# Toeplitz copies moved from GpSimd to ScalarE, and the last tile's end rewritten in three column pieces

## The chip, the cores and the metric

The kernel runs on the eight cores of one Trainium2 chip. Every core runs the same program on its own share of the batch; the cores don't talk to each other. A core has five engines with queues of their own: TensorE (PE, matrix products), VectorE (DVE), ScalarE (ACT), GpSimd (POOL) and SyncE (SP, which here only issues DMA transfers). They meet through semaphores. The metric is the device time of the slowest core in microseconds.

## The reference

One layer of a decoder, for eight prompts of 2048 tokens and for 128 short sequences of 8 tokens that carry states:

```
h  = rms_norm(x, norm1_g) * (1 + sc1) + sh1            # sh, sc, gt: from silu(c) @ w_ada
q, k, v, g, u, gate_r, gate_s = split(h @ w_in)
ret = rms_normalize(retention(rotary(q), rotary(k), v)) * silu(g)
ssm = gelu(s5(u));  ssm = ssm * sigmoid(ssm @ w_glu)   # s5: diagonal state-space scan
x  = x + gt1 * ((sigmoid(gate_r) * (ret @ w_br) + sigmoid(gate_s) * (ssm @ w_bs)) @ w_out)
h2 = rms_norm(x, norm2_g) * (1 + sc2) + sh2
x  = x + gt2 * (square(relu(h2 @ w_up)) @ w_down)
y  = rms_norm(x, norm_f_g)
```

with D = 1024, four retention heads of 128, 32 state-space groups of 16 channels and 64 states, and 4096 hidden columns in the MLP. The last line is rms_norm(x, g) = x / sqrt(mean(x*x) + 1e-6) * g. Outputs are y and the new states.

## The kernel before

A core has 2048 + 128 rows, that is 17 tiles (`NT`) of 128 tokens; tile 8 (`PD`) is the one with the decode sequences. There are three passes. Pass 1 (until about 355 us) runs over the tiles: normalise x, transpose, multiply by w_in, rotate q and k, retention; and beside it the state-space branch. Pass 2 joins the branches and makes x1 and the input of the MLP. Pass 3 is the MLP, in groups of four tiles and, as a last group, tile 16 alone.

The program is written as one list of instructions for each engine, in an order chosen by hand; `wait_ge` on a semaphore ties them together, and an engine that waits holds everything behind it.

**The state-space branch** works in chunks of 8 tokens. Inside a chunk it multiplies u by a 128x128 Toeplitz matrix for each group, `Toep`. Its entries are made early in the kernel, sent to HBM (`kdd`) and read back in shifted rows by eight loads into `Ttmp` (`load_toep` on SP, with the semaphore `d_toep`). They arrive in the order (l m) in each row and are needed in the order (m l); the permuting copies are made by `toep_1` on POOL in tile 8: four copies of 128x1024 elements in bf16, each of eight groups, from `Ttmp` to `Toep`, each counted on `t_Tp`. The reading step is 16 elements. `Toep` is first used by `out_S5(0)` on PE in tile 9, which waits for `t_Tp` 4. SP waits for the same count in tile 9 before it loads the decoder's state `SD`, for `decode_S5`.

**In a tile T of pass 1** the names that matter are these. PE: `front_1(T+1)` (L700, transposes of the next tile's normalised x, which wait for DVE's `front_xn`), `qk_1` (L726), `vg_1` (L745), `u_1` (L757), `gate_1` (L771) and `ret_1(T-1)` (L823, L839 for the decode tile), which waits for the mask product `Pm_1(T-1)`. DVE: `rot_1` (L1831 to L1835), `front_ms`, `Pm_1` (L1842), `gs_1` (L1846), `front_xn(T+2)` (L1804, 128x1024 f32 to bf16), `scan_S5` (L1920), `Rup_1` (L1858), `ms4_1(T-1)` (L1867, from the sums of squares), `retf_1` (L1874). ACT: `hT_1` (L1313, scale and shift behind the transposes), `qkT_1` (L1349), `front_sq` (L1308), `vb_1` (L1333, v out of PSUM), `tg_1` (L1340, tanh of g, which waits for POOL's rotation), `retT_1` (L1355), `uT_1` (L1362 or L1366, u out of PSUM), `ts_1` (L1379, tanh of a gate), `squares_1(T-1)` (L1393). POOL: `rot_1` (L2354 to L2359), `front_rs` (L2260), `rs4_1(T-1)` (L2365) and the copies (L2406). In tile 8 POOL's list stands so: rotation, row factor, a load of states (`R0b`), the four copies, `rs4_1`.

**The last tile of pass 3** (T = 16). `down_F` multiplies the hidden rows by w_down in two column halves of 512, into PSUM banks 6 and 7, with 32 products each. Behind each half DVE multiplies by the gate `gt2P` (L2239) and adds x1 (L2243), and ACT squares the result and sums it up (L1628). DVE adds the two sums (L2246) and makes the mean (L2248), POOL raises it to the power -1/2 (L2503), and DVE makes (x * factor) * norm_f_g for each half (L2252, one operation for both products). SP stores each half (L2822).

## Time and profile before

| | |
|---|---|
| median of 3 runs | 1066.79 us (1064.2 to 1119.83) |
| profiled execution | 1063.14 us, span of its slowest core 1061.6 us |
| spans of the eight cores | 1047.5 to 1061.6 us, granted TensorE clock 0.989 to 0.994 |
| PE, PE weight load | busy 974.7 and 604.8 us |
| DVE, ACT, POOL | busy 536.4, 390.9 and 298.5 us |

The profile is of core 1, the slowest. Times in it count from the span's start. A row of the timeline gives start, duration, engine, line and operation, and in brackets how long the engine had been idle before and which work released it. The granted clock is a share of TensorE's full 2.4 GHz; its lower level, 1.2 GHz, shows as 0.50.

### The profile page before, as it was taken

To read this page: it belongs to the slowest core of one execution; us is meant where nothing else is said; L and a number is where in the kernel's file an instruction comes from. 1 tells how busy PE (TensorE), PEld (TensorE's weight loads), DVE (VectorE), ACT (ScalarE), POOL (GpSimd) and SP (SyncE) were. 2 spreads that over 40 slices of the span, in tenths; PEclk is the share of its full clock that TensorE was granted. 3 is DMA by queue.
4 is the path that set the end of the run, shared out by engine and by line. 5 is a ranking of instruction groups with operands and counts; after the bars stand their busy time and mean duration, and the time that the engine had idled before them with its cause. 6 is when DMAs were issued, how large, how long until landed. Compare 5 with 4: busy or idle time off the path is not lost.

```text
span 1061.6 us, 25710 instructions; the slowest of 8 cores (1047.5 to 1061.6 us)
## 1 busy us (share of the span) xinstructions
PE 974.7 (92%) x9316; PEld 604.8 (57%) x9316; DVE 536.4 (51%) x1018; ACT 390.9 (37%) x870; POOL 298.5 (28%) x280
## 2 busy tenths in 40 slices
PE   0278999898999899999999999999999999999996
PEld 0135767576776787877786444444444444444463
DVE  4764556976688678975555221332233223321332
ACT  1317775564654435544354530033102310232011
POOL 1766884653454334433334100000000000000000
PEclk9999999998999999999999999999999999999998
DMA  9997879669594987959899993420233014300320
GB/s 168 182 177 184 169 170 182 167 113 184 132 178 116 199 160 182 248 158 228 225 250 191 224 185 86 141 78 1 81 101 116 1 61 139 99 1 30 101 85 35
DMA packets 124347, 146.72 MB, mean 138 GB/s; under 512 B 53560, under 2 KB 83000, under 8 KB 124224
## 3 DMA queue, kind: packets, MB, share of 16 engines
q1 hardware_dynamic: 86592, 89.11, 28.9%
q0 software_dynamic: 30720, 45.62, 28.2%
q10 hardware_dynamic: 6912, 10.36, 2.8%
q8 instruction: 77, 1.26, 0.5%
q14 instruction: 46, 0.38, 0.1%
HBM read 148.46 MB, written 42.21 MB: 180 GB/s over the span
## 4 chain that ended last, share of the span: by engine, by line
PE 80%; DMA 7%; DVE 5%; issue 4%; ACT 2%; POOL 2%; DVEq 0%; SPq 0%; POOLq 0%; ACTq 0%
PE PS L1219 21%; PE PS L1236 20%; PE PS L726 5%; PE PS L745 5%; PE PS L1055 4%; PE PS L771 4%; DMA arena<-w_in 4%; PE PS L1099 4%; PE PS L1252 3%; PE PS L757 2%; PE PS L1118 2%; PE PS L1141 2%; PE PS L1224 1%; DMA arena<-cols 1%; DMA tsd<-arena 1%
## 5 line engine op out<-in xcount | busy, mean ns | idle before, releaser
L1219 PE MATMUL PS<-arena 128*128 128x512 bf16 x1024 | 222.2, 379 | 0.5 <-DVE arena L2067 0.5
L1236 PE MATMUL PS<-arena 128*128 128x512 bf16 x960 | 209.6, 379 | 0.0
L1219 PEld LDWEIGHTS PS<-arena 128*128 128x128 bf16 x1024 | 100.0, 98 | 120.8 <-issue 0.7
L1236 PEld LDWEIGHTS PS<-arena 128*128 128x128 bf16 x960 | 93.3, 98 | 109.7
L2503 POOL TENSOR_TENSOR arena<-arena 128x1 f32<-128x1 f32 x17 | 9.3, 548 | 456.4 <-DVE arena L2205 430.1
L1598 ACT ACTIVATE arena<-PS 128x512 bf16<-128x512 f32 x136 | 80.1, 597 | 138.7 <-PE PS L1219 123.1
L2169 DVE TENSOR_TENSOR arena<-arena 128x512 bf16<-128x512 bf16 x136 | 57.3, 425 | 144.7 <-ACT arena L1598 144.4
L1313 ACT ACTIVATE arena<-PS,arena 128x128 bf16<-128x128 bf16 x256 | 92.9, 471 | 49.7 <-PE PS L700 31.7
L1604 ACT ACTIVATE arena<-arena 128x1024 bf16<-128x1024 f32 x16 | 16.9, 1056 | 222.2 <-DVE arena L2201 222.2
L2198 DVE TENSOR_TENSOR arena<-PS,arena 128x1024 f32<-128x1024 f32 x16 | 19.6, 1225 | 122.0 <-PE PS L1236 99.5
L726 PE MATMUL PS<-arena 128*128 128x512 bf16 x272 | 64.7, 393 | 10.7 <-DMA arena<-w_in 8.9
L1055 PE MATMUL PS<-arena 128*128 128x128 bf16 x1088 | 64.3, 219 | 4.7 <-issue 4.2
L2456 POOL TENSOR_TENSOR arena<-arena 128x1024 f32<-128x1024 f32 x17 | 44.3, 2609 | 83.6 <-DVE arena L2067 77.7
L1055 PEld LDWEIGHTS PS<-arena 128*128 128x128 bf16 x1088 | 61.4, 98 | 5.9 <-issue 5.7
L745 PE MATMUL PS<-arena 128*128 128x512 bf16 x272 | 61.6, 379 | 0.0
L700 PE MATMUL PS<-arena 128*128 128x128 bf16 x272 | 22.6, 231 | 42.4 <-DVE arena L1804 42.2
L1099 PE MATMUL PS<-arena 128*128 128x512 bf16 x272 | 61.3, 379 | 0.1
L771 PE MATMUL PS<-arena 128*128 128x128 bf16 x896 | 57.6, 225 | 2.2 <-issue 2.2
L2270 POOL TENSOR_TENSOR arena<-arena 128x16 f32<-128x16 f32 (+7 forms) x66 | 55.4, 839 | 8.5 <-POOL arena L2270 0.2
L771 PEld LDWEIGHTS PS<-arena 128*128 128x128 bf16 x896 | 53.6, 101 | 2.6 <-issue 2.3
L726 PEld LDWEIGHTS PS<-arena 128*128 128x128 bf16 x272 | 26.6, 101 | 41.7 <-issue 15.4
L1804 DVE TENSOR_SCALAR arena<-arena 128x1024 bf16<-128x1024 f32 x34 | 37.5, 1102 | 16.2 <-POOL arena L2260 15.9
(198 smaller groups left out, 1430.3 us busy)
## 6 DMA issues: line engine op xcount, KB each, us to landing
arena<-xin SPq DMA_DIRECT2D x34, 512.0 KB, 9.0
x1d<-arena SPq DMA_DIRECT2D x17, 512.0 KB, 7.6
arena<-x1d SPq DMA_DIRECT2D x17, 512.0 KB, 4.8
arena<-w_in POOLq DMA_DIRECT2D x4, 2048.0 KB, 38.6
arena<-w_ada POOLq DMA_DIRECT2D x8, 1024.0 KB, 14.0
arena<-w_up POOLq DMA_DIRECT2D x8, 1024.0 KB, 16.7
arena<-w_down POOLq DMA_DIRECT2D x4, 2048.0 KB, 52.6
yout<-arena SPq DMA_DIRECT2D x16, 512.0 KB, 3.0
```

Source lines behind the costliest of these rows:

```text
L726: ins = e.matmul(bank(j), lhsT=hT[:, k, :], rhs=wQK[:, k, j * 512:(j + 1) * 512], start=k == 0, stop=k == 7)
L745: ins = e.matmul(bank(2 + j), lhsT=hT[:, k, :], rhs=wVG[:, k, j * 512:(j + 1) * 512], start=k == 0, stop=k == 7)
L771: ins = e.matmul(bank(b)[:, mi * 128:(mi + 1) * 128], lhsT=wGs[:, k, m * 128:(m + 1) * 128], rhs=hT[:, k, :], start=k == 0, stop=k == 7)
L1055: ins = e.matmul(bank(hh)[:, mi * 128:(mi + 1) * 128], lhsT=wGr[:, k, m * 128:(m + 1) * 128], rhs=hT[:, k, :], start=k == 0, stop=k == 7)
L1099: ins = e.matmul(bank(out_bank(T) + hf), lhsT=mrg2[T % 2][:, k, :], rhs=wout[:, k, hf * 512:(hf + 1) * 512], start=k == 0, stop=k == 7)
L1219: ins = e.matmul(bank(2 + i % 4), lhsT=wup[pos // 4][:, k, pos % 4 * 128:(pos % 4 + 1) * 128], rhs=hTq[:, :, k, :], start=k == 0, stop=k == 7)
L1236: ins = e.matmul(bank(b + hf), lhsT=hid_of(g, j, f), rhs=wdn(f)[:, hf * 512:(hf + 1) * 512], start=n == 0 and f % 8 == 0, stop=n == 3 and ...
L1313: ins = e.activation(out=dst[:, k, :], in_=bankbf(b)[:, k * 128:(k + 1) * 128], func=AF.Identity, scale=scale_[:, k, 0:1], bias=shift_[:, ...
L1598: e.activation(out=rl2[i % 2], in_=bank(2 + i % 4), func=AF.Relu).then_inc(f_rl, 1)
L2169: e.tensor_tensor(out=hidc[pos], in0=rl2[i % 2], in1=rl2[i % 2], op=MUL).then_inc(f_hid, 1)
L2270: done(e.tensor_tensor(out=o, in0=a, in1=b, op=op))
L2456: e.tensor_tensor(out=x2[n % 2], in0=battn, in1=x2[n % 2], op=ADD).then_inc(p_x1, 1)
```

## The change

Three things are done.

1. The four Toeplitz copies leave POOL's list and go into ACT's. The first stands at the end of tile 7, the second in tile 8 behind the copy of u, the third in tile 8 behind the tanh of the gate's first half and before the squares, the last in tile 9 behind the copy of v. Each waits for the eight loads of `Ttmp` and for the transposed state weights.
2. The last tile's product with w_down is made in three column pieces, 0 to 511, 512 to 767 and 768 to 1023, into banks 6, 7 and 0, by a function of its own, `down_last`. Gate, sum and square follow for each piece.
3. The product with norm_f_g no longer waits for the row factor. DVE makes x * norm_f_g for columns 0 to 511 before it adds up the sums, and for columns 512 to 1023 behind the mean, while POOL makes the factor. Then DVE scales the first half and ACT the second, and SP stores each.

On ACT, around tile 8 (names: `PS` is PSUM, `arena` is SBUF; L1379 is the gate's tanh, L1313 and L1349 the transposed input and the copy of q and k, L1393 the squares). Before:

```order
L1383 DMA tsd<-arena 128x1024
L1313 ACTIVATE arena<-PS,arena 128x128 x8
L1349 COPY arena<-PS 128x1024
L1435 DMA hTd<-arena 128x1024
L1308 ACTIVATE arena<-arena 128x1024
L1333 CAST arena<-PS 128x512
L1340 ACTIVATE arena<-PS 128x512
L1355 COPY arena<-PS 128x512
L1362 CAST arena<-PS 128x512
L1439 DMA retd<-arena 128x512
L1379 ACTIVATE arena<-PS 128x512
L1393 ACTIVATE arena<-PS 128x128 x4
```

Now, where the copies are L1463 and the other lines have moved (L1401 for L1383, L1331 for L1313, L1397 for L1379, L1411 for L1393):

```order
L1401 DMA tsd<-arena 128x1024
L1463 COPY arena<-arena 128x1024
L1331 ACTIVATE arena<-PS,arena 128x128 x8
...
L1380 CAST arena<-PS 128x512
L1463 COPY arena<-arena 128x1024
L1457 DMA retd<-arena 128x512
L1397 ACTIVATE arena<-PS 128x512
L1463 COPY arena<-arena 128x1024
L1411 ACTIVATE arena<-PS 128x128 x4
...
L1351 CAST arena<-PS 128x512
L1463 COPY arena<-arena 128x1024
L1358 ACTIVATE arena<-PS 128x512
```

One copy now stands ahead of all of ACT's tile 8, two stand ahead of its squares, and one between v and tanh of g in tile 9.

On DVE, the end of the program, before:

```order
L2239 TENSOR_TENSOR arena<-PS,arena 128x512
L2243 TENSOR_TENSOR arena<-arena 128x512
L2239 TENSOR_TENSOR arena<-PS,arena 128x512
L2243 TENSOR_TENSOR arena<-arena 128x512
L2246 TENSOR_TENSOR arena<-arena 128x1
L2248 TENSOR_SCALAR arena<-arena 128x1
L2252 SCALAR_TENSOR_TENSOR arena<-arena 128x512 x2
```

Now:

```order
L2272 TENSOR_TENSOR arena<-PS,arena 128x512
L2276 TENSOR_TENSOR arena<-arena 128x512
L2272 TENSOR_TENSOR arena<-PS,arena 128x256
L2276 TENSOR_TENSOR arena<-arena 128x256
L2272 TENSOR_TENSOR arena<-PS,arena 128x256
L2276 TENSOR_TENSOR arena<-arena 128x256
L2278 TENSOR_TENSOR arena<-arena 128x512
L2281 TENSOR_TENSOR arena<-arena 128x1
L2283 TENSOR_TENSOR arena<-arena 128x1
L2285 TENSOR_SCALAR arena<-arena 128x1
L2286 TENSOR_TENSOR arena<-arena 128x512
L2288 TENSOR_SCALAR arena<-arena 128x512
```

Behind the last piece stand half-size gate and sum, one more small addition, and a product on each side of the mean; the work behind the row factor is one scaling in place of two products.

```diff
@@
...
         f_ss = t_dve
+        f_ya = t_exp
         d_y = sem("d_y")
@@
...
             return sum(1 for t in range(T + 1) if h2_at(t) == i)
+
+        LAST = ((0, 512, 6), (512, 768, 7), (768, 1024, 0))
 
@@
...
 
-                    if hf == 1 or T == NT - 1:
+                    if hf == 1:
                         ins.then_inc(f_dn, 1)
+
+            def down_last():
+                T = NT - 1
+                e.wait_ge(f_ga, T - 1)
+                for c0, c1, b in LAST:
+                    if b == 0:
+                        e.wait_ge(f_ga, T)
+                    for n, c in enumerate(F_ORDER):
+                        if c0 == 0:
+                            e.wait_ge(f_hid, 32 * 4 + (8 * c + 8) * up_banks(4) // 32)
+                        for f in range(8 * c, 8 * c + 8):
+                            ins = e.matmul(bank(b)[:, 0:c1 - c0], lhsT=hid_of(4, 0, f), rhs=wdn(f)[:, c0:c1], start=n == 0 and f % 8 == 0, stop=n == 3 and f % 8 == 7)
+                    ins.then_inc(f_dn, 1)
 
@@
...
                         state_dec(T)
-                    down_F(g, j)
+                        down_F(g, j)
+                    else:
+                        down_last()
 
@@
...
                 e.dma_start(out=retd[T], in_=retT2[T % 2].rearrange("p a b -> p (a b)")).then_inc(d_rts[T % 2], 16)
+
+            def toep_1(i):
+                e.wait_ge(d_toep, 128)
+                e.wait_ge(t_wst, 4)
+                g = slice(8 * i, 8 * i + 8)
+                e.copy(out=Toep[:, g, :].rearrange("p g (m l) -> p g m l", l=8), in_=Ttmp[:, g, :].rearrange("p g (l m) -> p g m l", l=8)).then_inc(t_Tp, 1)
 
@@
...
                 vb_1(T)
+                if T == 9:
+                    toep_1(3)
                 tg_1(T)
...
                 uT_1(T)
+                if T == 8:
+                    toep_1(1)
                 if T >= 2:
...
                     ts_1(T, 0)
+                if T == 8:
+                    toep_1(2)
                 if T >= 1 and T - 1 != PD:
@@
...
                     store_ts(T)
+                if T == 7:
+                    toep_1(0)
 
@@
...
             T = NT - 1
-            for hf in range(2):
-                c = slice(hf * 512, hf * 512 + 512)
-                e.wait_ge(f_x2, T + 1 + hf)
-                if hf == 0:
+            for i, (c0, c1, b) in enumerate(LAST):
+                e.wait_ge(f_x2, T + 1 + i)
+                if i == 0:
                     e.wait_ge(n_ms, 2 * NT + T)
-                e.activation(out=hbB[:, c], in_=x1q[:, c], func=AF.Square, accum_out=stat[:, 24 + 3 * hf:25 + 3 * hf]).then_inc(n_sq, 1)
+                e.activation(out=gt2P[:, c0:c1], in_=x1q[:, c0:c1], func=AF.Square, accum_out=stat[:, 29 + i:30 + i]).then_inc(n_sq, 1)
+            e.wait_ge(n_rs, 2 * NT + T + 1)
+            e.wait_ge(f_yo, T + 1)
+            e.activation(out=junkB[:, 512:1024], in_=junkB[:, 512:1024], func=AF.Copy, scale=stat[:, 26:27]).then_inc(f_ya, 1)
 
@@
...
             e.wait_ge(d_y, 16 * T)
-            for hf in range(2):
-                c = slice(hf * 512, hf * 512 + 512)
-                e.wait_ge(f_dn, T + 1 + hf)
-                e.tensor_tensor(out=junkB[:, c], in0=bank(down_bank(T) + hf), in1=gt2P[:, c], op=MUL).then_inc(f_ga, 1)
-                e.wait_ge(f_ga, T + 1 + hf)
-                if hf == 0:
+            for i, (c0, c1, b) in enumerate(LAST):
+                e.wait_ge(f_dn, T + 1 + i)
+                e.tensor_tensor(out=junkB[:, c0:c1], in0=bank(b)[:, 0:c1 - c0], in1=gt2P[:, c0:c1], op=MUL).then_inc(f_ga, 1)
+                e.wait_ge(f_ga, T + 1 + i)
+                if i == 0:
                     e.wait_ge(d_x1, 16 * (T + 1))
-                e.tensor_tensor(out=x1q[:, c], in0=junkB[:, c], in1=x1q[:, c], op=ADD).then_inc(f_x2, 1)
-            e.wait_ge(n_sq, 2 * NT + T + 2)
+                e.tensor_tensor(out=x1q[:, c0:c1], in0=junkB[:, c0:c1], in1=x1q[:, c0:c1], op=ADD).then_inc(f_x2, 1)
+            e.wait_ge(f_x2, T + 3)
+            e.tensor_tensor(out=junkB[:, 0:512], in0=x1q[:, 0:512], in1=gfb[:, 0:512], op=MUL).then_inc(f_ss, 1)
+            e.wait_ge(n_sq, 2 * NT + T + 3)
             e.wait_ge(n_rs, 2 * NT + T)
-            e.tensor_tensor(out=stat[:, 28:29], in0=stat[:, 24:25], in1=stat[:, 27:28], op=ADD).then_inc(f_ss, 1)
-            e.wait_ge(f_ss, N_WALL + 1)
-            e.tensor_scalar(out=stat[:, 25:26], in0=stat[:, 28:29], scalar1=1.0 / D, scalar2=EPS, op0=MUL, op1=ADD).then_inc(n_ms, 1)
+            e.tensor_tensor(out=stat[:, 28:29], in0=stat[:, 29:30], in1=stat[:, 30:31], op=ADD).then_inc(f_ss, 1)
+            e.wait_ge(f_ss, N_WALL + 2)
+            e.tensor_tensor(out=stat[:, 27:28], in0=stat[:, 28:29], in1=stat[:, 31:32], op=ADD).then_inc(f_ss, 1)
+            e.wait_ge(f_ss, N_WALL + 3)
+            e.tensor_scalar(out=stat[:, 25:26], in0=stat[:, 27:28], scalar1=1.0 / D, scalar2=EPS, op0=MUL, op1=ADD).then_inc(n_ms, 1)
+            e.tensor_tensor(out=junkB[:, 512:1024], in0=x1q[:, 512:1024], in1=gfb[:, 512:1024], op=MUL).then_inc(f_yo, 1)
             e.wait_ge(n_rs, 2 * NT + T + 1)
-            for hf in range(2):
-                c = slice(hf * 512, hf * 512 + 512)
-                e.scalar_tensor_tensor(out=junkB[:, c], in0=x1q[:, c], scalar=stat[:, 26:27], in1=gfb[:, c], op0=MUL, op1=MUL).then_inc(f_yo, 1)
+            e.tensor_scalar(out=junkB[:, 0:512], in0=junkB[:, 0:512], scalar1=stat[:, 26:27], scalar2=None, op0=MUL).then_inc(f_yo, 1)
 
@@
...
             assert steps[0] == N_POOL, steps
-            def toep_1():
-                e.wait_ge(d_toep, 128)
-                e.wait_ge(t_wst, 4)
-                for i in range(4):
-                    g = slice(8 * i, 8 * i + 8)
-                    e.tensor_copy(out=Toep[:, g, :].rearrange("p g (m l) -> p g m l", l=8), in_=Ttmp[:, g, :].rearrange("p g (l m) -> p g m l", l=8)).then_inc(t_Tp, 1)
-
             for T in range(3, NT):
@@
...
                     e.dma_start(out=R0b[:, s8].rearrange("p b h e -> p (b h e)"), in_=sret[:, s8].rearrange("p b c -> p (b c)"), max_dma_last_dim=4096).then_inc(d_R0b, 16)
-                if T == 8:
-                    toep_1()
                 if T == 14:
@@
...
                     else:
-                        for hf in range(2):
-                            c = slice(hf * 512, hf * 512 + 512)
-                            e.wait_ge(f_yo, T + 1 + hf)
-                            e.dma_start(out=yout[T][:, c], in_=junkB[:, c]).then_inc(d_y, 16)
+                        e.wait_ge(f_yo, T + 2)
+                        e.dma_start(out=yout[T][:, 0:512], in_=junkB[:, 0:512]).then_inc(d_y, 16)
+                        e.wait_ge(f_ya, 7)
+                        e.dma_start(out=yout[T][:, 512:1024], in_=junkB[:, 512:1024]).then_inc(d_y, 16)
                     if T == PD - 1:
```

## Rows read from the trace of the kernel before

**Rows 1.** Page, part 1: engine, busy us (share of the span), instructions.

```profile
PE 974.7 (92%) x9316; PEld 604.8 (57%) x9316; DVE 536.4 (51%) x1018; ACT 390.9 (37%) x870; POOL 298.5 (28%) x280
```

**Rows 2.** Timeline of PE, tiles 8 and 9: start, duration, line [idle before].

```profile
182.64 0.61 PE L700 MATMUL PS<-arena 128*128 128x128 bf16 x8
...
186.54 0.39 PE L784 MATMUL PS<-arena 128*128 128x128 bf16 x4
...
202.42 1.01 PE L700 MATMUL PS<-arena 128*128 128x128 bf16 x8 [4.53 <-DVE arena L1804]
...
207.80 0.39 PE L784 MATMUL PS<-arena 128*128 128x128 bf16 x4
...
217.27 0.22 PE L839 MATMUL PS<-arena 128*128 128x128 bf16 x1 [1.38 <-DVE arena L1842]
```

**Rows 3.** Windows: stretch, us, busy of PE, PEld, DVE, ACT, POOL, PEclk, DMA.

```profile
202.00:206.00 4.00, 3.58 (x16) 1.92 (x17) 3.37 (x8) 0.56 (x2) 0.42 (x1) 0.57 0.43 134
...
218.00:222.00 4.00, 4.00 (x127) 3.82 (x125) 2.02 (x5) 1.66 (x3) 0.00 (x0) 0.64 0.59 37
```

**Rows 4.** Line L1804, whole span: ns of one min/median/max, first and last start.

```profile
L1804 DVE TENSOR_SCALAR arena<-arena x34: 741/754/9102, 28.1 to 591.8; 128x1024 bf16<-128x1024 f32 x34
```

**Rows 5.** Timeline of DVE and POOL, tiles 8 to 10.

```profile
193.17 9.10 DVE L1804 TENSOR_SCALAR arena<-arena 128x1024 bf16<-128x1024 f32 x1
193.79 7.93 POOL L2406 COPY arena<-arena 128x1024 bf16<-128x1024 bf16 x4
...
205.22 0.15 DVE L1867 SCALAR_TENSOR_TENSOR arena<-arena 128x4 f32<-128x4 f32 x1
...
225.92 0.16 DVE L1867 SCALAR_TENSOR_TENSOR arena<-arena 128x4 f32<-128x4 f32 x1 [5.80 <-ACT arena L1393]
```

**Rows 6.** Groups of ACT by line and shape: busy us, mean ns | idle before.

```profile
L1349 ACT COPY arena<-PS 128x1024 bf16<-128x1024 bf16 x17 | 17.5, 1028 | 9.2 <-PE PS L786 7.9 <-issue 0.7 <-ACT arena L1379 0.6
...
L1513 ACT CAST arena<-arena 128x2048 bf16<-128x2048 f32 x2 | 7.5, 3764 | 0.0
```

**Rows 7.** Timeline of ACT, tiles 8 and 9.

```profile
184.45 2.90 ACT L1313 ACTIVATE arena<-PS,arena 128x128 bf16<-128x128 bf16 x8 [0.95 <-ACT arena L1379]
...
193.74 0.59 ACT L1362 CAST arena<-PS 128x512 bf16<-128x512 f32 x1 [1.04 <-PE PS L757]
...
196.09 0.28 ACT L1393 ACTIVATE arena<-PS 128x128 bf16<-128x128 f32 x1
...
197.01 0.22 ACT L1393 ACTIVATION_READ_ACCUMULATOR arena<-PS 128x1 f32 x1
...
214.74 0.60 ACT L1340 ACTIVATE arena<-PS 128x512 f32<-128x512 f32 x1 [2.18 <-POOL arena L2356]
```

**Rows 8.** Timeline of all engines, the end of the span.

```profile
1053.46 0.69 DVE L2239 TENSOR_TENSOR arena<-PS,arena 128x512 f32<-128x512 f32 x1 [5.35 <-PE PS L1236]
...
1055.93 0.16 DVE L2246 TENSOR_TENSOR arena<-arena 128x1 f32<-128x1 f32 x1 [0.99 <-ACT arena L1628]
...
1057.51 1.41 DVE L2252 SCALAR_TENSOR_TENSOR arena<-arena 128x512 f32<-128x512 f32 x2 [1.16 <-POOL arena L2503]
1058.34 0.99 SPq L2822 DMA_DIRECT2D yout<-arena  x2
```

**Rows 9.** Groups of DVE by line and shape.

```profile
L1835 DVE TENSOR_TENSOR arena<-PS,arena 128x256 f32<-128x256 f32 x34 | 14.0, 413 | 0.0
```

**Rows 10.** Line L596 at 589 to 590 us, the last quarter of w_down.

```profile
L596 POOL DMA_DIRECT2D arena<-w_down x1: 943/943/943, 589.2 to 589.2; - x1
DMA to landing us min/median/max: 59.0/59.0/59.0
```

**Rows 11.** Timeline of PE, first products with w_down.

```profile
640.25 20.88 PE L1252 MATMUL PS<-arena 128*128 128x512 bf16 x96
```

**Rows 12.** Line L2601, the last two of the eight loads of Ttmp.

```profile
L2601 SPq DMA_DIRECT2D arena<-kdd x2: 742/2060/3377, 164.8 to 165.6; - x2
DMA to landing us min/median/max: 11.4/12.2/13.0
```


## The prediction

> **What bounds the kernel now.** I read the page's engine shares first: TensorE (PE) is busy 92% of the span, every other engine about half or less [rows 1]. So an edit is worth what it takes from PE's idle time, its slow-clock time, or the stretch after PE's last matmul. Next I read PE's timeline around the moved copies. In tile 8 PE does its work without a hole, and then tile 9's first transposes wait 4.53 us for VectorE (DVE) at L1804, the normalised input of tile 10 [rows 2]. The two pairs of rows there also time one and the same piece of work, transposes plus the first product with w_in: 182.64 to 186.54 is 3.90 us in tile 8, 202.42 to 207.80 is 5.38 us in tile 9. The granted clock explains it: 0.57 of full speed in the 4 us from 202, that is mostly the lower level of 1.2 GHz, right after PE had stood idle [rows 3]. So the hole costs 4.53 + 1.48 = 6.0 us of PE, and a second wait of 1.38 us follows at 217.27, for DVE's mask product L1842 [rows 2].
>
> Why was DVE late? L1804 normally takes 0.75 us (median of 34); here it took 9.10 us, the longest of all [rows 4]. It started at 193.17, and the four Toeplitz copies on GpSimd (POOL) ran from 193.79 to 201.72; DVE ended 0.5 us behind them [rows 5]. DVE and POOL evidently cannot run these two together. The chain after it is DVE's own: scan, state update, L1867 at 205.22, a wait of 1.4 us for POOL's row factor of it, and then work without a gap to L1842, on which PE waits.
>
> **The change, part by part.**
>
> *Copies leave POOL.* L1804 falls to its median, 0.75 us: it ends at 193.9. PE's wait for it is gone, so PE goes from tile 8 to tile 9 at 197.9 (202.42 - 4.53). With the full clock it would reach the place of the second wait at 217.27 - 1.38 - 4.53 - 1.48 = 209.9. But what PE needs there is L1842, and that hangs on DVE's chain behind L1867, which needs ScalarE's (ACT) sums of squares. From L1867 at 205.22 to PE's start at 217.27 the distance is 12.05 us [rows 2, 5]; all of it hangs on L1867, and the change leaves it as it is. So the question is when L1867 can start, and this is set by the new copies.
>
> *Price of one copy on ACT.* The trace has no Toeplitz copy on ACT. Lower bound: L1349, as many bf16 elements read in a row, 1.03 us. Upper bound: L1513, which reads f32 with a stride of 16 elements in the same pattern and takes 3.76 us for 2048 elements, 1.88 us for 1024 [rows 6]; POOL's own 2.0 us is close to that [rows 5]. The Toeplitz copy also strides 16 elements, so I take 1.9 us.
> The Trainium skill (SBUF — State Buffer, the note on cachelines behind the port table) says that SBUF is read in lines of 16 bytes and that a stride of over 8 bf16 elements pays for each new line; by it the copy would be dear, as I take it, and where only the row count mattered it would be 1.03. Nothing here has yet shown it for bf16.
>
> *Where the copies stand.* The first stands at the end of tile 7, before the transposed input of tile 9. That ACT work starts at 184.45 now with 0.95 us idle before it [rows 7]; a copy from 183.5 to 185.4 pushes it by about 1 us. PE wants its result only in tile 9, at 197.9 or later; what comes behind it on ACT in tile 8 slides by the same 1 us and meets ACT's idle times of over 1 us between v, g and u (one of them 1.04 us [rows 7]). I cost it at nothing; without that cover it would be 1 us. The second stands behind the copy of u (ends 194.3): 194.3 to 196.2, which delays the tanh of the gate by some 0.6. The third stands right before the squares: tanh to 196.7, copy to 198.6. The squares (four with their read-outs, from 196.09 to the last one's end at 197.23 now [rows 7]) then run 198.6 to 199.7, and L1867 starts at about 199.9 in place of 205.22. **Gain at the place of the second wait: 5.3 us** (PE starts at 211.95, after waiting 2.0 us instead of 1.38). With copies of 1.03 us the squares would end at 198.3: gain 6.8 us. The fourth copy stands in tile 9 between the copy of v and the tanh of g. There ACT sits idle 2.18 us for POOL's rotation [rows 7], which covers 1.9 us. Behind its count (t_Tp) SP holds the load of the decoder's state, which waits for tile 9's rotation too, an event of the same moment. I estimate at most 1.5 us of delay; the DVE work that it feeds stands ahead of a wait of 5.80 us for ACT, at 225.92 [rows 5]: nothing.
>
> *The first slow clock* (1.48 us) lies on PE, not on the ACT/DVE chain, so it is already within the 5.3. The second dip (0.64 of full speed at 218 to 222 [rows 3]) again follows a wait, and a wait of 2 us stays: I count it as unchanged. If it went, up to 0.36 x 4 = 1.4 us more.
>
> *Last tile.* PE does 32 products of 512 columns plus 64 of 256 instead of 64 of 512; the columns are the same, so nothing; PE ends at 1053.4 as before. Behind it: gate product and sum over 256 columns cost 0.41 each (as L1835) instead of 0.69 [rows 8, 9]: -0.56. ACT's square falls from about 0.6 to 0.4, between its rows of 128 and 512 columns (0.28 and 0.60 [rows 7]): -0.2. DVE's new product of columns 0 to 511 with norm_f_g (0.69) runs beside that square and its read-out and ends some 0.1 later: +0.1. One more small addition, 0.16 [rows 8] and some 0.1 to hand on: +0.27. So POOL's power starts about 0.4 us earlier. Now the row factor lets DVE start at 1057.51 and two products of 0.75 follow, with an output load to HBM each, the second issued at 1059.0 [rows 8]. After it: half the row by DVE (0.45, from half the elements of L1804's 0.75) and half by ACT (0.6) side by side; SP issues the first at +0.6 and the second some 0.4 later: at +1.0 against +1.5, -0.5. **Tail: -0.9 us**, bounds 0.4 and 1.1.
> DVE's product of columns 512 to 1023 lies in the 1.2 us of the row factor. It reads two tensors in SBUF. The Trainium skill (SBUF — State Buffer, SBUF: two separate sides) calls the pair of ports of DVE and GpSimd an exclusive lock, also for a DVE operation with two SBUF inputs against a GpSimd one that reads SBUF. By it POOL's power would wait for that product, some 0.2 us, and the tail would give 0.7; with no such wait, 0.9. The trace shows only the other direction, L1804 waiting for POOL [rows 5].
>
> **Sum:** 5.3 + 0.9 = 6.2 us. The profiled execution took 1063.14 us (span 1061.6): 1063.14 - 6.2 = 1056.9. It lies 3.65 under the median of the runs (1066.79) and 1.1 under the lowest (1064.2): against these 1060.6 and 1058.0. I take **1058.5 us**, nearest the lowest run, since profile and lowest run agree within 0.1%.
>
> **Rivals.**
> - *All of PE's loss comes back.* Copies are cheap (1.03), DVE is no longer the bound, and the second dip goes too: 6.8 to 7.4, plus 1.4, plus 0.9 = 9.1 to 9.7 us, 1054 against the profile. For it: the idle time of ACT in tile 8. Against it: L1513's row.
> - *The early gain is lost downstream.* From 570 to 645 us the weights of the MLP are still in flight: the last quarter of w_down lands 59.0 us behind its issue at 589.2, at 648.2; PE takes it up two thirds into the 96 products from 640.25, at 654.2 [rows 10, 11], 6.0 us later. If that transfer stands where it is while PE comes 5.3 us earlier, it just fits; if HBM traffic of eight cores pushes it by a few us more, the gain shrinks to 1 to 3 us. For the gain: its issue is set off by the same chain that moves ahead. Time 1060 to 1063.
> - *Slower: the first copy waits for its data.* On ACT, at the end of tile 7, the copy waits for the eight loads of Ttmp, and everything of tile 8 stands behind it: the transposed input, q and k, v, tanh. POOL asked for them only at 193.8. The last landed at about 165.6 + 13.0 = 178.6 [rows 12], 4.9 us before 183.5. ACT has about 2 us of slack in front of PE. It decides from a landing 4.9 + 2 + 6.2 = 13 us later than seen; at 15 us the time is 2 us above before. Nothing in the trace has the loads that late, so little chance.
> - *The unhiding does not work:* L1804 stays long since other POOL work takes the copies' place. POOL has nothing else to do there until L1867 [rows 5]; small.
>
> **How the numbers follow.** Forecast (gain 4 to 8 us) 0.6; all comes back 0.15; lost downstream 0.2; slower 0.05. The range goes from the first rival less a little (1053) to the second against the median of the runs (1066.79 - 1.5, about 1065): 1053 to 1065. Two per cent of this time, about what a measurement of this kernel can tell from no change, is 21 us; none of the cases but a very late load reaches that: faster by over 2% 0.02, within 2% 0.95, slower 0.03.
>
> **What will show it.** L1804's longest near 193 us under 1.2 us instead of 9.10. No wait of PE for L1804 in tile 9, no half clock behind it. PE's wait for L1842 at about 212 of some 2 us. Toeplitz copies on ACT of 1.9 us (1.0 if I am wrong on the stride). From the last matmul's end to the span's end 8.2 us now, 7.3 after. The prediction falls if PE shows a new wait on ACT in tile 8 or 9, a new one on w_down near 650 us, or if the power on POOL starts later than 3 us behind PE's end.

## The result

Beside the kernel before, on one chip, the change took 1064.85 us (median of 20 runs) against 1068.08 (20 runs): ratio 0.9958, 95% interval 0.9938 to 0.9979, that is **4.5 us less** (2.2 to 6.6). The two medians lie only 3.2 us apart because they count all runs, while the ratio leaves out disturbed ones, in which the cores of one die or of both ran at a lower clock. Two later measurements on other chips gave 0.9952 (0.9923 to 0.9981) and 0.9950 (0.9922 to 0.9977), 5.1 and 5.3 us less.

The forecast was 1058.5 us, 8.3 under the median shown. The time came out 0.15 us inside the upper edge of the range. The gain is half to two thirds of what the number announced by the ratios, and 0.39 of it by the two medians. The sum of the parts, 6.2 us, lies inside all three intervals.

The time is that of the slowest of eight cores, and which one that is changes with each run: in the profiled execution of the change their spans go from 1044.1 to 1060.1 us. So I also use the **mean core**: the mean of the eight cores' spans, averaged over the runs, less the same of before on the same chip, with its 95% interval. In the two later measurements of the change it is -4.7 +- 0.9 and -5.5 +- 1.3 us.

The timeline of PE (start, duration, line, [idle before]) on the slowest core of the change answers to [rows 2]:

```profile
181.65 0.61 PE L703 MATMUL PS<-arena 128*128 128x128 bf16 x8
182.10 3.62 PE L729 MATMUL PS<-arena 128*128 128x512 bf16 x16
185.55 0.39 PE L787 MATMUL PS<-arena 128*128 128x128 bf16 x4
...
196.74 0.61 PE L703 MATMUL PS<-arena 128*128 128x128 bf16 x8
197.18 3.62 PE L729 MATMUL PS<-arena 128*128 128x512 bf16 x16
200.64 0.39 PE L787 MATMUL PS<-arena 128*128 128x128 bf16 x4
...
211.32 0.27 PE L842 MATMUL PS<-arena 128*128 128x128 bf16 x1 [2.42 <-DVE arena L1876]
```

The wait of 4.53 us ahead of tile 9 is gone, and so is the slow clock behind it: the transposes and the first product take 3.9 us in both tiles (181.65 to 185.55 and 196.74 to 200.64). A wait of 2.42 us stands at L842, the L839 of before. From the start of tile 8 (its first transposes) to that product PE needs 29.7 us on six of eight cores, where before it needed 34.6 or 34.7 on all eight: **5.0 us** less. One core needs 30.7, as PE also stands 0.7 us idle at L870, where the program waits for a piece of the weights w_ada; one needs 37.1, which is told below.

What sets it, in the timelines of ACT (answering to [rows 7]) and of DVE (to [rows 5]):

```profile
183.34 2.06 ACT L1463 COPY arena<-arena 128x1024 bf16<-128x1024 bf16 x1 [0.84 <-ACT arena L1397]
...
193.23 2.08 ACT L1463 COPY arena<-arena 128x1024 bf16<-128x1024 bf16 x1
195.21 0.60 ACT L1397 ACTIVATE arena<-PS 128x512 bf16<-128x512 f32 x1
195.69 2.05 ACT L1463 COPY arena<-arena 128x1024 bf16<-128x1024 bf16 x1
197.63 0.29 ACT L1411 ACTIVATE arena<-PS 128x128 bf16<-128x128 f32 x1
...
205.63 2.15 ACT L1463 COPY arena<-arena 128x1024 bf16<-128x1024 bf16 x1
208.78 0.60 ACT L1358 ACTIVATE arena<-PS 128x512 f32<-128x512 f32 x1 [1.00 <-POOL arena L2392]
```

```profile
192.18 1.11 DVE L1838 TENSOR_SCALAR arena<-arena 128x1024 bf16<-128x1024 f32 x1
193.21 2.32 DVE L1954 TENSOR_TENSOR_SCAN arena<-arena 128x512 f32<-128x512 f32 x2
195.46 0.85 DVE L1892 SCALAR_TENSOR_TENSOR arena<-arena,PS 128x128 f32<-128x128 f32 x4
198.96 0.16 DVE L1901 SCALAR_TENSOR_TENSOR arena<-arena 128x4 f32<-128x4 f32 x1 [2.65 <-ACT arena L1411]
```

L1838 is the L1804 of before: 1.11 us in place of 9.10. DVE now waits 2.65 us for ACT's squares, which stand behind the third copy. The last of them is read out at 198.8. From L1901 (the L1867 of before) to PE's start at L842 it is 12.36 us, 12.05 before.

The granted clock shows what the 2.42 us leave behind (us, busy of PE, PEld, DVE, ACT, POOL, PEclk, DMA share, GB/s), answering to [rows 3]:

```profile
209.00:213.00 4.00, 1.68 (x53) 1.71 (x54) 3.90 (x10) 1.94 (x4) 1.62 (x2) 0.78 0.55 133
213.00:217.00 4.00, 4.00 (x103) 3.73 (x100) 1.07 (x3) 2.05 (x4) 0.00 (x0) 0.50 0.45 29
```

The first half clock of before (0.57 from 202) is gone, the second (0.64 from 218) has become a longer one: 0.50, the level of 1.2 GHz, through the whole of 213 to 217.

The end of the span, answering to [rows 8]:

```profile
1055.11 0.68 DVE L2286 TENSOR_TENSOR arena<-arena 128x512 f32<-128x512 f32 x1
1055.40 0.80 POOL L2530 TENSOR_TENSOR arena<-arena 128x1 f32<-128x1 f32 x1 [25.60 <-DVE arena L2285]
1056.30 0.49 DVE L2288 TENSOR_SCALAR arena<-arena 128x512 f32<-128x512 f32 x1 [0.51 <-POOL arena L2530]
1056.35 0.72 ACT L1662 ACTIVATE arena<-arena 128x512 f32<-128x512 f32 x1 [2.01 <-POOL arena L2530]
1056.86 0.33 SPq L2847 DMA_DIRECT2D yout<-arena  x1
1057.29 0.38 SPq L2849 DMA_DIRECT2D yout<-arena  x1
```

From the end of PE's last matmul to the span's end it is 7.4 us, 8.2 before: 0.8 less. POOL's power (L2530) takes 0.80 us here and ends at 1056.20; the other 16 of the kernel take 0.55. It began while DVE's product of two tensors in SBUF, L2286, still ran, to 1055.79.

### The profile page after: what moved, and what is told of

Same layout as the page of the kernel before. It is cut to its first block, busy times and chain, and to the rows that moved or that the text cites. A ratio compares the mean times of both kernels' runs of the same rounds, so it can differ in the third digit from the quotient of the medians.

```text
span 1060.1 us, 25795 instructions; the slowest of 8 cores (1044.1 to 1060.1 us)
## 1 busy us (share of the span) xinstructions
PE 974.1 (92%) x9348; PEld 607.4 (57%) x9348; DVE 528.9 (50%) x1022; ACT 399.7 (38%) x877; POOL 291.4 (27%) x276
## 4 chain that ended last, share of the span: by engine, by line
PE 79%; DMA 12%; DVE 3%; issue 3%; ACT 2%; POOL 1%; SPq 0%; ACTq 0%; DVEq 0%; POOLq 0%
PE PS L1222 19%; PE PS L1239 17%; PE PS L729 5%; PE PS L748 5%; PE PS L774 5%; PE PS L1058 4%; PE PS L1102 4%; DMA arena<-w_in 4%; PE PS L1268 2%; PE PS L760 2%; PE PS L1144 2%; PE PS L1121 2%; DMA arena<-cols 1%; PE PS L1227 1%; ACT arena L1331 1%
## 5 line engine op out<-in xcount | busy, mean ns | idle before, releaser
L1222 PE MATMUL PS<-arena 128*128 128x512 bf16 x1024 | 222.2, 379 | 0.5 <-DVE arena L2101 0.5
L1239 PE MATMUL PS<-arena 128*128 128x512 bf16 x896 | 197.4, 381 | 0.0
L1222 PEld LDWEIGHTS PS<-arena 128*128 128x128 bf16 x1024 | 100.1, 98 | 120.8 <-issue 0.7
L1239 PEld LDWEIGHTS PS<-arena 128*128 128x128 bf16 x896 | 87.5, 98 | 103.6 <-issue 2.2
L2530 POOL TENSOR_TENSOR arena<-arena 128x1 f32<-128x1 f32 x17 | 9.6, 563 | 457.8 <-DVE arena L2239 432.2
L1331 ACT ACTIVATE arena<-PS,arena 128x128 bf16<-128x128 bf16 x256 | 92.9, 472 | 48.2 <-PE PS L703 28.3
L729 PE MATMUL PS<-arena 128*128 128x512 bf16 x272 | 63.0, 386 | 9.7 <-DMA arena<-w_in 8.1
L1058 PE MATMUL PS<-arena 128*128 128x128 bf16 x1088 | 64.2, 219 | 7.3 <-issue 5.7
L1058 PEld LDWEIGHTS PS<-arena 128*128 128x128 bf16 x1088 | 61.4, 98 | 8.4 <-issue 8.3
L748 PE MATMUL PS<-arena 128*128 128x512 bf16 x272 | 61.6, 379 | 0.0
L1102 PE MATMUL PS<-arena 128*128 128x512 bf16 x272 | 61.3, 379 | 0.1
L774 PE MATMUL PS<-arena 128*128 128x128 bf16 x896 | 56.2, 222 | 1.4 <-issue 1.4
L703 PE MATMUL PS<-arena 128*128 128x128 bf16 x272 | 21.5, 224 | 38.6 <-DVE arena L1838 38.4
L774 PEld LDWEIGHTS PS<-arena 128*128 128x128 bf16 x896 | 52.5, 100 | 1.8 <-issue 1.5
L729 PEld LDWEIGHTS PS<-arena 128*128 128x128 bf16 x272 | 26.1, 99 | 39.4 <-issue 12.2
L748 PEld LDWEIGHTS PS<-arena 128*128 128x128 bf16 x272 | 25.7, 98 | 30.9 <-issue 2.1
```

The lines of the kernel that those rows point to most:

```text
L729: ins = e.matmul(bank(j), lhsT=hT[:, k, :], rhs=wQK[:, k, j * 512:(j + 1) * 512], start=k == 0, stop=k == 7)
L748: ins = e.matmul(bank(2 + j), lhsT=hT[:, k, :], rhs=wVG[:, k, j * 512:(j + 1) * 512], start=k == 0, stop=k == 7)
L774: ins = e.matmul(bank(b)[:, mi * 128:(mi + 1) * 128], lhsT=wGs[:, k, m * 128:(m + 1) * 128], rhs=hT[:, k, :], start=k == 0, stop=k == 7)
L1058: ins = e.matmul(bank(hh)[:, mi * 128:(mi + 1) * 128], lhsT=wGr[:, k, m * 128:(m + 1) * 128], rhs=hT[:, k, :], start=k == 0, stop=k == 7)
L1102: ins = e.matmul(bank(out_bank(T) + hf), lhsT=mrg2[T % 2][:, k, :], rhs=wout[:, k, hf * 512:(hf + 1) * 512], start=k == 0, stop=k == 7)
L1222: ins = e.matmul(bank(2 + i % 4), lhsT=wup[pos // 4][:, k, pos % 4 * 128:(pos % 4 + 1) * 128], rhs=hTq[:, :, k, :], start=k == 0, stop=k == 7)
```

## The experiments

### The two halves alone, and the change again

```diff
 toep_only: before, with its four copies moved to ACT as in the change
 tail_only: before, with the last tile's end of the change
```

> The changed kernel once more, as the yardstick for the three others on the same chip. Theory A (the sum was right, only the level it was set against was too low): 5 to 6 us under the kernel before, ratio 0.994 to 0.995. Theory B (a part of the gain is lost again on cores whose Ttmp loads land late, since the first copy then holds all of ScalarE's tile 8): 3 to 5 us, ratio 0.995 to 0.997, and in the profile one or more of the eight cores with a wait of several us ahead of that copy.

> Only the Toeplitz copies moved to ScalarE, the last tile's end as before. Theory A: 5.0 us of the 5.8 that the two traces show come from here, so about 5 us under the kernel before (0.9953); the last matmul-to-end stretch stays at 8.2 us. Theory B: 3 to 4 us.

> Only the last tile's end changed, the Toeplitz copies on GpSimd as before. Both theories: the stretch behind the last matmul falls from 8.2 to 7.4 us on every core, 0.8 us of 1067 (ratio 0.9992), which is near what five rounds can tell. L1804 (here with its new number) still takes 9.1 us in tile 8 on every core.

On one chip: the change 0.9952, mean core -4.7 +- 0.9; the copies alone 0.9956 (0.9926 to 0.9986), -4.5 +- 1.4; the tail alone 0.9986 (0.9955 to 1.0017), -1.7 +- 1.4 us. From tile 8's start to L842 the first takes 29.7 us and the last 34.6 or 34.7 on every core; toep_only takes 29.7 on six cores, and 31.5 and 37.2 on the two where PE waits for a piece of w_ada. From PE's end to the span's end the three take 7.4, 8.0 and 7.5 us. The halves add up within their intervals, and most of it is the copies.

That the copies alone shorten the end, 8.2 to 8.0, was not expected. On every core POOL's last power starts 0.65 us behind the start of the mean where POOL has the copies (before, tail_only) and 0.36 behind it where it has none (toep_only, the change); why, no run tells.

### Does DVE wait for the whole run of POOL's copies?

```diff
-                if T == 8:
-                    toep_1(2)        (ACT; toep_1(3) of tile 9 likewise)
+                if T == 8:
+                    toep_pool()      (POOL: copies 2 and 3, back to back)
```

> Two of the four copies (the first two) on ACT as in the change, the last two on POOL back to back, where before had all four. It tells whether DVE's L1804 (L1838 here) waits for the whole run of copies or loses a fixed time. If it waits until POOL's last copy ends: it takes 9.1 - 4.0 = 5.1 us, PE's wait for it in tile 9 is 0.5 us in place of 4.5, and from tile 8's start to L842 PE needs 34.8 - 4.0 = 30.8 us. If a copy merely slows DVE while it runs, it takes 0.75 + 4.0 or less and PE does not wait.

On one core of this kernel: DVE's line (ns of one), then the timelines of POOL and of PE.

```profile
L1834 DVE TENSOR_SCALAR arena<-arena x1: 5225/5225/5225, 188.4 to 188.4; 128x1024 bf16<-128x1024 f32 x1
```

```profile
189.04 4.04 POOL L2438 COPY arena<-arena 128x1024 bf16<-128x1024 bf16 x2
```

```profile
193.78 0.61 PE L703 MATMUL PS<-arena 128*128 128x128 bf16 x8 [0.67 <-DVE arena L1834]
...
208.62 0.22 PE L842 MATMUL PS<-arena 128*128 128x128 bf16 x1 [1.59 <-DVE arena L1872]
```

DVE's instruction is recorded 0.6 us ahead of the copies and ends 0.55 us behind the last of them (193.63 against 193.08), with two copies as with four: 5.22 us and 9.10 us. It does not get between two copies. PE waits 0.67 us, and the stretch is 30.7 or 30.8 us on all eight cores, as forecast. So the place of the gain, and its dependence on the copies' length, are shown. This kernel's time was taken once only and is not compared.

### Where the copies stand, and the ceiling without them

```diff
 first_late:  the four copies behind u(8), behind the gate's first tanh (8), behind v(9), behind the gate's first tanh (9)
 moved4:      the four copies behind u(8), at the end of tile 8, behind v(9), behind the gate's first tanh (9)
 no_copies:
-  e.copy(out=Toep[:, g, :]..., in_=Ttmp[:, g, :]...)
+  e.copy(out=Toep[:, 8 * i, 0:8], in_=Ttmp[:, 8 * i, 0:8])
```

> The changed kernel with two of the four copies moved later: none at the end of tile 7, one behind the copy of u in tile 8, one at the end of tile 8, one behind the copy of v in tile 9, one behind the gate's tanh in tile 9. If the squares held back by a second copy set VectorE's chain: the squares end 2.0 us earlier, PE's wait for the mask product falls from 2.4 to about 0.5 us, 2 us less than the changed kernel. Theory B adds: no core can wait for Ttmp in front of tile 8, so the slowest core gains more, 2 to 4 us less than the changed kernel. Theory A: 2 us less and no more. If the later last copy makes SP's load of the decoder's state late: a new wait on VectorE in tile 9 and no gain.

> The change, but each of the four Toeplitz copies is cut to 8 elements, so most of the Toeplitz matrix is not filled. No engine does the copying: this is the ceiling of any placing of the copies. Both theories: from the start of tile 8 to the first product of tile 8's retention on the decoder path (L842) PE needs 27.7 us, as with the copies moved behind the squares (27.8), against 29.7 of the change and 34.8 of before; PE's wait at L842 falls from 2.4 to about 0.6 us. Theory 1 (what is gained there arrives at the end): about 2 us less than the change, ratio to before 0.993. Theory 2 (transfers of tiles 11 to 13 that do not move take it back): tiles 12 and 13 take longer instead (mean over the cores of 37.0 us before and 38.6 in the four kernels with the copies on ACT; here 39 to 41), and the ratio stays near 0.995.

> The change with its first copy taken from the end of tile 7: the copies stand behind u of tile 8, behind the tanh of g in tile 8, behind v of tile 9 and behind the tanh of g in tile 9. One of eight cores of the change waited 7.2 us on ACT for the loads of Ttmp in the first copy, and PE 5.3 us behind it. Here the first copy comes 10 us later, so no core should wait for these loads. As one copy still stands right before the squares, PE's wait at L842 should stay at 2.4 us and the stretch at 29.7 us. If that rare wait costs the slowest core something: ratio 0.994; if not, 0.995 as the change.

(The tanh behind which copies stand is that of a gate, L1397, not that of g, L1358, as some expectations have it.) The change and moved4 were measured on one chip, no_copies and first_late on another, each against before on its own chip. The stretch is that of the median core:

| kernel | PE's wait at L842 | tile 8 to L842 | ratio | mean core |
|---|---|---|---|---|
| the change | 2.4 us | 29.7 us | 0.9952 | -4.7 +- 0.9 |
| first_late | 2.4 | 29.7 | 0.9914 (0.9872 to 0.9956) | -6.4 +- 1.7 |
| moved4 | 0.6 | 27.7 | 0.9953 (0.9921 to 0.9985) | -5.5 +- 1.5 |
| no_copies | 0.1 | 27.2 | 0.9862 (0.9814 to 0.9911) | -11.0 +- 1.7 |

On one of the change's eight cores the first copy did wait for its data, a rival of the prediction:

```profile
188.33 2.05 ACT L1463 COPY arena<-arena 128x1024 bf16<-128x1024 bf16 x1 [7.18 <-DMA arena<-kdd]
```

```profile
194.33 0.59 PE L807 MATMUL PS<-arena 128*128 128x128 bf16 x4 [5.28 <-ACT arena L1367]
```

In all, eleven kernels have the first copy there; in their profiled executions it waited for these loads on 3 of 88 cores, 1.2 to 8.2 us. In first_late none did, but on two of its cores PE waited 4.0 and 1.8 us at L870 instead, and its time is not below the change's beyond the intervals: too rare to settle.

(The local numbers of moved4 are those of moved4_ts12, the kernel with the same places further down.) Two microseconds less at L842 did not show in moved4's time. The kernel without copies is 2.5 us ahead of the change and of first_late at L842; at the end its mean core is 4.6 +- 1.4 us ahead of first_late's on the same chip. (Against the change the table gives 6.3, over two chips.) In its windows the clock does not fall:

```profile
213.00:217.00 4.00, 4.00 (x50) 3.05 (x49) 0.16 (x1) 3.59 (x12) 0.35 (x1) 1.00 0.30 49
```

I added up, for each core, the time at the half clock between L842 and PE's last matmul, and took half of it as work lost. No_copies loses 1.1 us a core. The nine kernels with the change's wait at L842 (the change, its two repetitions, toep_only, first_late, zero_toep and the ts12 of below, three times) lose 5.2. The three whose PE comes late to L842 (before, tail_only, copy_lm below) lose 3.1.

Close to L842 this goes with the wait. Within 10 us behind it the half clock stands on all 72 cores of the nine kernels (wait 2.4 us), on 6 of 8 of half_pool (1.6) and of straight (1.0), on 4 of 8 of moved4_ts12 (0.6), and on none of no_copies. Over all the rest of the span it does not: straight loses 4.9 us a core, moved4_ts12 5.3, and lm_order, whose PE never waits at L842, 5.1. So the 4.1 us between the nine and no_copies are not shown to come from that wait. In time the nine take 2.6 us more than no_copies from L842 to PE's end.

### Is it the content of the matrix?

```diff
-  e.copy(out=Toep..., in_=Ttmp...)
+  e.activation(out=Toep..., in_=Ttmp..., func=AF.Copy, scale=0.0)
```

> The change, with each Toeplitz copy multiplied by 0.0 on its way: the matrix is filled with zeros, so its products add nothing. Work, order and durations of all engines stay. It tells why the kernel without the copies ran 10 us below before, with almost no stretch at the half clock (0.7 a core after tile 8, in place of 2.5 to 3): if it was the matrix's content (unfilled there), this kernel also has under one such stretch a core and its mean core is some 3 us shorter than the change's; if it was that PE no longer stood idle at L842 and later, this kernel is as the change: stretches 2.5 a core, PE's wait at L842 2.4 us, ratio 0.995.

It was as the change: 29.7 us to L842, 2.4 us of wait, 0.9941 (0.9912 to 0.9970), mean core -5.8 +- 1.4, and 4.7 us a core lost to the half clock. The content of the matrix has no part in what no_copies saves.

### What a copy costs

```diff
 copy_lm:    out=Toep[:, g, :].rearrange("p g (m l) -> p g l m"), in_=Ttmp "... -> p g l m"
 straight:   both in a row (the permutation is left out)
 moved4_ts12_lm: moved4, copy_lm's order, and ts12 (below)
```

> The change, with the four copies on ACT walking in the order of the source: they read Ttmp in a row and write Toep with a stride of 8 elements of bf16 (16 bytes), where the change reads with a stride of 16 elements (32 bytes) and writes in a row. Same elements, same result. Theory a (the 2.05 us of a copy come from the strided read): about 1.03 us, as L1367's 1024 elements read in a row; then the squares of tile 8 end 1 us earlier, PE's wait at L842 is 1.4 us in place of 2.4 and the stretch from tile 8's start to L842 is 28.7 us. Theory b (each new 16 bytes costs, on the write side too): between 1.5 and 2.1 us, nothing moves. Time under a: 1 us less than the change (ratio 0.994), under b 0.995.

> The change, with the copies reading and writing in a row; the entries of the Toeplitz matrix then stand in the wrong order, which leaves the permutation out of the computation. This is the price of the copy without any stride: 1.03 us if the stride explains the 2.05 us, 2.05 if it is something else about ACT's copy out of SBUF. With 1.03 us PE's wait at L842 is 1.4 us and the stretch from tile 8's start to L842 28.7 us, ratio 0.994.

> Three edits on the change: the copies behind u of tile 8, at the end of tile 8, behind v and behind the tanh of g in tile 9; tile 12's tanh without the wait for tile 11's store; and the copies reading in a row, writing with a stride of 8 elements. If a copy takes about 1.03 us, the one behind u delays the squares by 0.5 us instead of 1.5, PE's wait at L842 (0.65 with the slow copies, none without copies) is about 0.1, and the half clock right behind it, on four of eight cores with the slow copies and on none without them, goes with it: ratio 0.989, near the ceiling of 0.986. If a copy still takes 2 us: 0.992, as without this third edit.

The same 1024 elements a row, by the order in which they are walked (ns of one, min/median/max; one fence for each kernel, in the order read with stride, both in a row, written with stride):

```profile
L1463 ACT COPY arena<-arena x4: 2049/2070/2146, 183.3 to 205.6; 128x1024 bf16<-128x1024 bf16 x4
```

```profile
L1463 ACT COPY arena<-arena x4: 1039/1048/1113, 179.3 to 200.2; 128x1024 bf16<-128x1024 bf16 x4
```

```profile
L1463 ACT COPY arena<-arena x4: 4741/4820/4871, 180.9 to 210.2; 128x1024 bf16<-128x1024 bf16 x4
```

In a row 1.05 us, read with a stride of 32 bytes 2.07, **written with a stride of 16 bytes 4.82**. Both my theories for copy_lm fell: I had bounded it at 2.1. In it PE waits for ACT in two tiles,

```profile
189.39 0.38 PE L807 MATMUL PS<-arena 128*128 128x128 bf16 x4 [1.15 <-ACT arena L1367]
...
209.06 0.59 PE L807 MATMUL PS<-arena 128*128 128x128 bf16 x4 [5.10 <-ACT arena L1367]
...
215.83 0.22 PE L842 MATMUL PS<-arena 128*128 128x128 bf16 x1 [0.97 <-DVE arena L1876]
```

the stretch is 36.4 us on the median core, and on the mean core the gain of moving the copies is gone: -0.3 +- 1.3. (The ratio, from the slowest cores alone, is 0.9958, 0.9929 to 0.9987, as of the change; the two do not agree, and I go by the mean core, whose interval is the narrower.) Beside zero_toep on the same chip, which has the change's copies, it is 5.5 +- 1.3 us slower. moved4_ts12_lm was slower than before on the mean core, +4.7 +- 1.6, ratio 1.0033 (1.0000 to 1.0065): two copies of 4.8 us stand in tile 9 there. With the straight copies the stretch is 28.0 us, PE waits 0.98 us at L842, the ratio is 0.9863 (0.9796 to 0.9929) from four runs, and the mean core is 2.6 +- 2.3 us ahead of zero_toep's. So the length of a copy on ACT moves the time with the sign, and in the two comparisons on one chip about the size, that the chain gives it.

### Is the gain given back at the stores of the gate's tanh?

On 38 of the 72 cores of the nine kernels ACT's first tanh of the gate in one tile waits for the store of the tile before, 0.9 to 6.1 us; in before, tail_only and copy_lm on 6 of 24. The longest of the change's repetition (core 3), with the first tanh of the next tile:

```profile
250.51 0.60 ACT L1397 ACTIVATE arena<-PS 128x512 bf16<-128x512 f32 x1 [5.42 <-DMA tsd<-arena]
...
270.72 0.60 ACT L1397 ACTIVATE arena<-PS 128x512 bf16<-128x512 f32 x1 [1.31 <-PE PS L774]
```

I took the waiting tanh for that of tile 12, and the edit frees tile 12's:

```diff
-                    else:
+                    elif T != 12:
                         e.wait_ge(d_tss, 16 * (T - TG))
 ...
+                if T == 12:                       (in store_ts, ahead of the store)
+                    e.wait_ge(d_tss, 16 * (T - TG))
```

> The change, and in tile 12 the tanh of g no longer waits for the store of tile 11's (the two tiles use different buffers; the wait moves to just before tile 12's own store). Theory 2 (transfers take part of the gain back): ACT's wait on that store, 1.3 to 5.5 us on 16 of 32 cores of the kernels with the copies on ACT, is gone, PE's wait at L926 with it, and the mean length of tiles 12 and 13 falls from 38.6 to about 37.5 us; time about 1 us under the change, ratio 0.994. Rival a: the store was late only because the queues are full, and PE then waits for the next thing in them, the pieces of w_ada (L870): tiles 12 and 13 stay at 38.6 and the ratio at 0.995. Theory 1: the store's wait is chance and does nothing to the slowest core: 0.995.

> Two edits on the change: the copies at four other places of ACT's order (behind u of tile 8, at the end of tile 8, behind v and behind the tanh of g in tile 9), and tile 12's tanh without the wait for the store of tile 11. Locally 27.8 us from the start of tile 8 to L842 in place of 29.7. Theory 1: 2 us less than the change, and 1 more by the store: 0.992. Theory 2: pieces of w_ada now end the waits (seven of eight cores waited 0.9 to 5.1 us for them with the copies moved), so 0.9945, no better than the change with the store's wait removed.

> The change with tile 12's tanh of g freed from the wait for tile 11's store, once more, since few of its runs counted the first time (there the mean core was 7.6 us under before, the change 4.8 and 5.8 us). If the store's wait matters: mean core some 1.5 us under the change's, ratio 0.993; if not, 0.995.

> The change with tile 12's tanh of g freed from the wait for tile 11's store, now on the same chip as the change itself. Before, on other chips than the change, its mean core was 6.9 and 7.6 us under before. If the store's wait takes a part of the gain back, its mean core is 1 to 2 us under that of the change beside it; if the difference was between chips, they agree within 0.6 us.

> The change once more, beside the same kernel with tile 12's tanh freed from the wait for tile 11's store, on one chip. Mean core 5 to 6 us under before (4.8 the first time, 5.8 with the copies times zero), ratio 0.995.

The edit missed. L1397 runs twice a tile from tile 3 on, 28 times, and the one that waits for the store is the 17th: tile 11's, which waits for tile 10's store. Tile 12's, the 19th, waited 1.3 us for PE's product on every core of all these kernels, with the edit and without it. On core 0 of ts12 both stand as before:

```profile
254.47 0.60 ACT L1397 ACTIVATE arena<-PS 128x512 bf16<-128x512 f32 x1 [5.95 <-DMA tsd<-arena]
...
273.96 0.60 ACT L1397 ACTIVATE arena<-PS 128x512 bf16<-128x512 f32 x1 [1.26 <-PE PS L774]
```

The wait for the store is there on 7, 5 and 4 of 8 cores of ts12, ts12b and ts12c. So these are three more measurements of the change's own behaviour, and moved4_ts12 is one of moved4's. On three chips they gave 0.9899, 0.9926 and 0.9962, mean core -7.6 +- 2.0, -6.9 +- 1.0 and -4.7 +- 1.0; moved4_ts12 gave 0.9923 (0.9888 to 0.9957), -7.1 +- 1.7. After the first two I held ts12 for better than the change; side by side on one chip it was not, -4.7 against the change's -5.5 +- 1.3. So far apart lie kernels that behave alike, between chips and by chance.

What the store's wait costs stays open. In the nine kernels the cores that wait take 20.0 us for tile 11, the others 17.7; but from L842 to PE's end they take 832.4 +- 1.4 us against 831.1 +- 1.4, which does not tell them apart. (The expectations, here and of no_copies, number these tiles by one too many: their tiles 12 and 13 are 11 and 12.)

### The whole computation without copies

```diff
-                    e.dma_start(out=Ttmp[a:128:8], in_=kdd[...])
+                    e.dma_start(out=Toep[a:128:8], in_=kdd[...])        (behind t_wst 4)
-  e.copy(out=CL[:, part].rearrange("p g (m l) -> p g m l", l=8), in_=Cl "p g l m -> p g m l")
+  e.copy(out=CL[:, part], in_=Cl[:, part].rearrange("p g l m -> p g (l m)"))
-                e.dma_start(out=dst[hf], in_=yg...)
+                for l in range(8):
+                    e.dma_start(out=dst[hf][l:128:8], in_=yg[16 * l:16 * l + 16]...)
```

> The change with no Toeplitz copy at all and the whole computation kept. The matrix is loaded straight to its place (the eight loads wait for the transposes out of that place, done by then) and stays in the order of the loads, columns (l m); so does its partner CL, whose two casts on ACT now write in the order they read; the rows of the state-space output then come in the order (l m), and its store to HBM puts them back, in 8 transfers of 16 partitions instead of one of 128, the same 128-byte pieces. ACT, DVE and POOL do 8.3 us less copying than in the change or before. Theory (what PE loses at the copies is an idle time behind them): from tile 8's start to L842 27.2 us, as with the copies cut to nothing, no half clock behind it, mean core 11 us under before, ratio 0.986. Rival: SP, which hands out the eight stores (some 3 us a time), comes late with the loads of U8 and x behind them, and PE waits for these in tiles 12 to 22: f.i. 3 us lost, ratio 0.989 or more.

> The kernel without Toeplitz copies (columns in the order of the loads), and tile 12's tanh of g without the wait for tile 11's store. If ACT's wait on that store is what lengthens tiles 12 and 13 on some cores, the mean core is 0.5 to 1 us under the same kernel with the wait; if the queues are simply full there, no difference. Ratio 0.985 or 0.986.

Locally as forecast for lm_order: 27.1 us to L842 on seven of eight cores, and 51.8 from tile 8's start to tile 11's on the mean core against 58.4 before. In the end nothing: 1.0008 (0.9969 to 1.0047) and 0.9989 (0.9958 to 1.0020), mean core -1.5 +- 1.4 and -2.3 +- 1.4. The stores of the state-space output are now 64 issues on SP (ns of one), the loads behind them come late, and PE waits in pass 2 at L914 on every core, 0.5 to 4.2 us, 2.8 in the mean:

```profile
L2591 SPq DMA_DIRECT2D ysd<-arena x64: 318/461/2477, 216.8 to 465.2; - x64
```

On another core, in SP's own timeline, two groups of eight:

```profile
391.79 3.82 SPq L2591 DMA_DIRECT2D ysd<-arena  x8
...
421.87 6.01 SPq L2591 DMA_DIRECT2D ysd<-arena  x8
```

and PE's wait behind them (which of the engines' waits ended last):

```profile
L914 PE MATMUL PS<-arena x64: 196/225/262, 397.3 to 428.8; 128*64 128x64 bf16 x64
its engine sat idle before it (us, times) until:
  issue: 4.3, 1
  ACT arena L1331: 4.2, 1
```

(The releaser named, L1331, had long been done; in the program this product waits for the load of U8.) From pass 2's start to PE's end a mean core takes 4.9 us more than before, and the tail is 0.7 us longer than the change's. That fits the rival that the expectation named. It is not the whole of it: behind 330 us these two kernels also lose 2.8 and 3.8 us a core to the half clock, before 0.2, and no run takes the two apart. No variant that keeps the whole computation was shown to beat the change. The lowest mean cores among them, -6.4 of first_late and -7.1 of moved4_ts12, are of the chip on which ts12, the change in all but name, had -7.6.

## Why the prediction was right or wrong

- **The place and the mechanism: right.** L1804 at 1.11 us, no wait ahead of tile 9, no half clock behind it, as said, and of the two traces' 5.8 us 5.0 lie there. That DVE waits out the run of copies, half_pool shows.
- **5.3 us at the second wait: 5.0.** Counted from tile 8's first transposes, which lie 1.0 us earlier here, L1901 starts at 199.95, where the prediction had 199.9, though a copy takes 2.07 us in place of 1.9. The chain of DVE behind it takes 12.36 us in place of 12.05, so PE waits 2.4 instead of 2.0.
  The stride rule weighed there (the Trainium skill, SBUF — State Buffer, the note on cachelines) agrees with the trace for the read: 1.05 us in a row, 2.07 with a step of 32 bytes. For a write with a step of 16 bytes, which by that note would still be free, the runs show 4.82 us, and the measurement decides.
- **"The second slow clock is unchanged": wrong, by about a microsecond.** From L842 to the start of tile 11 the work lost to the half clock rose from 1.1 to 2.8 us a core (+1.7 +- 0.4; before alone has 1.7), and the stretch took 0.7 +- 0.5 us more: the nine kernels with the change's wait against the three without the gain. I had priced the removed half clock as inside the 5.3, and kept the later one as it was; it grew with the longer wait ahead of it.
- **Downstream nothing: open, probably not quite.** From tile 11's start to PE's end the same nine kernels take 1.6 +- 1.6 us more than the three. Not at w_down, where the rival had it: from its first product to PE's end a median core takes 419.3 us, 419.2 before. Whether the wait for the store of the gate's tanh is it, no run tells: the edit meant for it left it in place.
- **The first copy covered: right on seven of the change's eight cores.** On the eighth the "slower" rival struck: the copy waited 7.2 us and PE 5.3; I had taken the landing seen on one core for that of all.
- **The fourth copy covered: right**, L1358 still waits 1.00 us for POOL.
- **Tail 0.9: 0.8, by other parts.** POOL's power starts 0.8 us earlier behind PE's end, not 0.4; 0.3 of this comes with the copies' leaving POOL, which I had not seen. It then takes 0.80 us, where without DVE's product beside it (toep_only) it takes 0.55, so it ends 0.5 earlier. From there to the span's end it is 3.9 us in place of 4.2: 0.3, where I had 0.5.
  The note that I had weighed (the Trainium skill, SBUF — State Buffer, SBUF: two separate sides) expects a delay of the power beside that product. The 0.25 us between the change and toep_only agree with it; the tail of 0.7 that I had worked out by it did not come.
- **The step that failed is the level.** The sum was 6.2 us, against the shown median 1060.6. I then took 1058.5, "nearest the lowest run, since profile and lowest run agree". Both are low draws of a time whose runs spread over more than the gain, and the lowest of three runs says little of the median. That choice alone added 2.1 us to a gain of 6.2 (and 3.4 against the 1068.08 that before measured beside the change). That the time still fell inside the range, by 0.15 us, is luck. What the runs show in its place: a gain is counted from the median and in a ratio. 6.2 us of 1066.79 is 0.9942; measured were 0.9950 to 0.9958, which is 5 us. Of the 1.2 us left, 0.3 is the copy's chain, 0.1 the tail and 0.7 (+- 0.5) the second half clock; the rest is within what the ratios can tell.
